# A decoder trunk's expert stage: four windows in one block, the weight chain drawn together, and the samples' work set among the tiles' rows

**Profile.** The page is one execution under the profiler, slowest core; times in us unless marked ns, Lnnn a source line. Parts: engine busy times, 40 slices in busy tenths (PEclk is TensorE's granted clock), DMA queues, the critical chain, the costliest instruction groups (busy, mean ns, idle before and its releaser), DMA issues. The chain is left out here.

```text
span 4338.8 us, 42911 instructions
## 1 busy us (share of the span) xinstructions
PE 2595.0 (60%) x12614; PEld 1464.7 (34%) x12614; DVE 2509.2 (58%) x5542; ACT 663.9 (15%) x1793; POOL 2225.1 (51%) x2244
## 2 busy tenths in 40 slices
PE   6953977747377556384764646685565233545374
PEld 2532564226233542072354305433551011111130
DVE  1228345665942975686288567824957785457502
ACT  1113111011142111112311111142111000000100
POOL 0017400024657656656775565666547655665465
PEclk8975988869669777686987778797787556677566
DMA  6515424748989999999999899999999999999998
GB/s 222 178 59 164 123 86 151 242 123 310 390 335 396 345 387 358 365 403 392 408 363 387 347 350 395 385 397 356 322 354 378 342 343 339 404 382 407 338 346 279
DMA packets 557825, 1372.44 MB, mean 316 GB/s; under 512 B 67034, under 2 KB 258787, under 8 KB 556396
## 3 DMA queue, kind: packets, MB, share of 16 engines
q0 software_dynamic: 306176, 1107.44, 66.6%
q1 hardware_dynamic: 232988, 245.48, 17.0%
q10 hardware_dynamic: 18432, 16.79, 1.1%
HBM read 1357.75 MB, written 11.95 MB: 316 GB/s over the span
## 5 line engine op out<-in xcount | busy, mean ns | idle before, releaser
L2491 POOL DMA_INDIRECT arena<-in_peer_u_dram,arena x1056 | 1041.1, 986 | 1141.2 <-DVE arena L2545 479.8
L2491 POOL DMA_INDIRECT arena<-in_peer_v_dram,arena x1056 | 1036.0, 981 | 585.8 <-issue 264.7
L2545 DVE CUSTOM_DVE_ANT_0 arena<-arena,banks 128x1024 f32<-128x1024 f32 x960 | 1123.6, 1216 | 71.6 <-DMA arena<-in_peer_u_dram,arena 52.0
L2650 PE MATMUL banks<-arena 128*32 128x512 f32 x4096 | 679.0, 796 | 400.5 <-DMA arena<-in_peer_v_dram,arena 387.9
L2650 PEld LDWEIGHTS banks<-arena 128*32 128x32 f32 x4096 | 145.4, 130 | 839.8 <-issue 836.1
L826 PE MATMUL banks<-arena 128*128 128x256 f32 (+1 forms) x1024 | 246.7, 402 | 21.0 <-PEq L816 21.0
L2202 POOL DMA_INDIRECT arena<-in_cache_sb_k_dram,arena x64 | 84.0, 1313 | 332.2 <-POOLq L2195 305.3
L826 PEld LDWEIGHTS banks<-arena 128*128 128x128 f32 x1024 | 204.1, 202 | 64.1 <-issue 33.0
L2545 DVE CUSTOM_DVE_ANT_0 arena<-arena 128x1024 f32<-128x1024 f32 (+1 forms) x96 | 114.6, 1229 | 177.3 <-DMA arena<-in_peer_u_dram,arena 175.1
L653 PE MATMUL banks<-arena 128*9 128x512 f32 x384 | 184.8, 639 | 31.7 <-PEq L651 18.2
L820 PE MATMUL banks<-arena 128*128 128x264 f32 (+1 forms) x768 | 180.6, 397 | 16.9 <-PEq L816 15.4
(11 more groups left out here) (361 smaller groups left out, 3807.6 us busy)
## 6 DMA issues: line engine op xcount, KB each, us to landing
arena<-in_w_in_dram SPq DMA_DIRECT2D x52, 1024.0 KB, 14.9
arena<-in_w_ada_dram SPq DMA_DIRECT2D x24, 2048.0 KB, 10.0
arena<-in_w_out_dram SPq DMA_DIRECT2D x24, 1024.0 KB, 13.4
arena<-in_peer_wq_dram SPq DMA_DIRECT2D x24, 1024.0 KB, 11.8
arena<-in_peer_u_dram,arena POOLq DMA_INDIRECT x1056, 7.8
arena<-in_peer_v_dram,arena POOLq DMA_INDIRECT x1056, 7.1
arena<-in_cache_sb_k_dram SPq DMA_DIRECT2D x128, 128.0 KB
arena<-in_cache_sb_v_dram SPq DMA_DIRECT2D x128, 128.0 KB
```

What stands on the lines that cost most here:

```text
L2491: pool_.indirect_dma_start(G_[g % GR][0:b.parts, :], None, tables[0 if which == "u" else 1], bass.IndirectOffsetOnAxis(ap=rows_of, axis=0) ...
L2545: vec.tensor_tensor_reduce(row, row, h, 1.0, 0.0, ALU.mult, ALU.add, b.AV[0:b.parts, n:n + 1]).then_inc(freed_by_dve, 1)
L2650: last = pe_.matmul(ps[6 + i][j * QUAD:(j + 1) * QUAD, :], DR[:, r % NDR, j, :], G_[b.of_row[4 * r + j] % GR][:, i * GBLK:(i + 1) * GBLK], ...
```

**Old kernel.**

- Median of 3 runs: 4350.94 us (4344.27 to 4359.38)
- Profiled execution: 4340.62 us, span 4338.8 us
- GpSimd busy (issue of the transfers): 2225.1 us, 51%
- VectorE busy: 2509.2 us, 58%
- TensorE busy (matmul): 2595.0 us, 60%, mean granted clock 0.757
- ScalarE busy: 663.9 us, 15%
- Transfers of `u` and `v` rows: 1056 and 1056, 1107.44 MB
- HBM traffic over the span: 316 GB/s

**Computes.**

```python
def peer_ffn(h, wq, sub_keys, u_tab, v_tab):
    ...
    def expert_block(args):
        xk, ik, gk = args
        act = jax.nn.gelu(jnp.einsum('nd,ned->ne', xk, u_tab[ik]).astype(jnp.float32), approximate=False)
        return jnp.einsum('ne,ned->nd', (gk * act).astype(v_tab.dtype), v_tab[ik])
...
    x = x + gt2 * peer_ffn(h2, peer_wq, peer_keys, peer_u, peer_v)
```

**Change tried.** The four expert windows become one block, so no engine waits for the others between them; a first step of the next window's mixers waits for the additions of the window before. The links of the weight chain follow the last dot at once instead of the first `v` rows: gelu at the step after the last dot, gates and transpose at the next, the copy at the one after. For the first tile of each unit, eight dots of the second tile (HEAD) are set between its last dot and its first `v` row. In the first expert window, the samples' sums are interleaved with the first tile's dots; in the last, the samples' dots are interleaved with the last tile's sums, and the samples' sums use other PSUM banks. The copy of the tokens to PSUM, which dots then read, and the load of the gain move to fit this order.

```diff
-COPY_AT = 5
-FROM_PSUM = 8
+HEAD = 8
+COPY_AFTER = 2
+PSUM_AFTER = 4
...
+            def after_experts(batches):
+
+                def waits(eng):
+                    def program():
+                        eng.wait_ge(added, batches)
+                        yield
+                    return program
...
-                rows = [(lo + (1 - lo) * (n // 4 + 1) / (b.n // 4), i, n, which, b) for i, (which, b, lo) in enumerate(phase) for n in range(b.n)]
+                rows = [(lo + (hi - lo) * (n // 4 + 1) / (b.n // 4), i, n, which, b) for i, (which, b, rows, lo, hi) in enumerate(phase) for n in rows]
...
+                if which == "u" and n == b.n - 1:
+                    b.begin_at = step + 1
+                if which == "u" and not b.sample and n == b.ahead + FLUSH_AFTER:
+                    b.copy_at, b.from_psum = step + COPY_AFTER, n + COPY_AFTER + PSUM_AFTER
...
+                begins = [step for step, row in enumerate(walked) if row == ("v", b, 0)][0]
+                before, other, _ = walked[begins - 1]
+                b.dots_before = 0
+                if begins - b.begin_at <= HEAD:
+                    b.turn_at = b.begin_at + 1
+                elif before == "v" and not other.sample:
+                    b.turn_at = begins + FLUSH_AFTER
+                else:
+                    b.turn_at = begins
+                    b.dots_before = owners[other.of_dot[other.n - 1]][1]
...
-                    if step == 0:
+                    if which == "v" and n == 0 and not b.sample and b.part == 0:
+                        if b.turn > 1:
+                            sp_.wait_ge(added, b.turn)
                         sp_.dma_start(GP, modulation_rows(b.l, Unit(b.l, [0]), 5 * D, 6 * D)).then_inc(gain_loaded, 16)
...
-                    if which == "v" and n == 1:
...
-                        vec.sem_inc(gated, 1)
+                    for done in batches:
+                        if step == done.begin_at + 1:
+                            vec.wait_ge(gelu_done, 1).then_inc(gelu_done, -1)
+                            w = done.AV[0:done.parts, 0:done.n]
+                            vec.tensor_tensor(w, w, done.gate, ALU.mult).then_inc(dve_own, 1)
+                            vec.wait_ge(dve_own, 1).then_inc(dve_own, -1)
...
+                            vec.sem_inc(gated, 1)
+                            if not done.sample and done.clears:
+                                vec.wait_ge(freed_by_pe, done.previous.last_by_pe)
+                                vec.memset(DR, 0.0).then_inc(cleared, 1)
...
+                    for done in batches:
+                        if not done.sample and done.hp is not None and step == done.copy_at:
+                            if not last and done.banks_left > 0:
+                                act_.wait_ge(flushed, done.banks_left)
+                            if not last and done.dots_left > 0:
...
+                        if step == done.begin_at:
+                            act_.wait_ge(dots_done, 1).then_inc(dots_done, -1)
+                            w = done.AV[0:done.parts, 0:done.n]
+                            act_.activation(w, w, ACT.Gelu).then_inc(gelu_done, 1)
+                        if not done.sample and step == done.turn_at + 1:
+                            act_.wait_ge(weights_turned, 1).then_inc(weights_turned, -1)
+                            act_.copy(WT, ps[6][:, 0:P]).then_inc(act_own, 1)
+                            act_.wait_ge(act_own, 1).then_inc(act_own, -1)
+                            if done.clears:
+                                act_.wait_ge(cleared, 1).then_inc(cleared, -1)
+                            done.diagonals = 0
...
-                        if not b.sample and n == 3:
-                            act_.wait_ge(weights_turned, 1).then_inc(weights_turned, -1)
-                            act_.copy(WT, ps[6][:, 0:P]).then_inc(act_own, 1)
-                            act_.wait_ge(act_own, 1).then_inc(act_own, -1)
-                            b.diagonals = 0
-                        while not b.sample and n >= 3 and b.diagonals < min(QUAD, n // 4 + 2):
+                        while not b.sample and step > b.turn_at and b.diagonals < min(QUAD, n // 4 + 2):
...
-                    if which == "v" and not b.sample:
-                        if t == 2:
+                    for done in batches:
+                        if not done.sample and step == done.turn_at:
                             pe_.wait_ge(gated, 1).then_inc(gated, -1)
-                            if b.turn > 0:
-                                pe_.wait_ge(flushed, b.turn)
-                            pe_.transpose(ps[6][:, 0:P], b.AV, ident).then_inc(weights_turned, 1)
+                            if done.turn > 0:
+                                pe_.wait_ge(flushed, done.turn)
+                            if done.dots_before > 0:
+                                pe_.wait_ge(freed_by_dve, done.dots_before)
+                            pe_.transpose(ps[6][:, 0:P], done.AV, ident).then_inc(weights_turned, 1)
...
-                            if r == 0 and b.turn > 0:
-                                pe_.wait_ge(flushed, b.turn)
...
                                 pe_.wait_ge(partial_sums, 1).then_inc(partial_sums, -1)
                                 for i in range(2):
-                                    last = pe_.matmul(ps[6 + i][0:NB, :], SELECT, H2S[:, i * GBLK:(i + 1) * GBLK], start=True, stop=True)
+                                    last = pe_.matmul(b.sums[i][0:NB, :], SELECT, H2S[:, i * GBLK:(i + 1) * GBLK], start=True, stop=True)
...
+        def block_of(windows):
+
             with nc.Block() as block:
...
-                        programs["pool"]()
+                    for run_pool, _ in windows:
+                        run_pool()
 
                 @block.sync
                 def _(sp):
-                    run("sp", sp_)
+                    for _, run in windows:
+                        run("sp", sp_)
...
-        window([paced(early, 35)], [], [])
+        block_of([window([paced(early, 35)], [], [])])
...
+        expert_windows = []
         for k, u in enumerate(units):
             a, b = (tile_batch(u, i) for i in range(2))
-            phases = [[("u", a, 0.0)], [("v", a, 0.0)], [("u", b, 0.0)], [("v", b, 0.0)]]
+            all_of = lambda which, b, lo=0.0, hi=1.0: (which, b, range(b.n), lo, hi)
+            phases = [[all_of("u", a)], [("u", b, range(HEAD), 0.0, 1.0)], [all_of("v", a)], [("u", b, range(HEAD, b.n), 0.0, 1.0)], [all_of("v", b)]]
             if k == 0:
                 s = sample_batch(0)
-                phases = [[("u", s, 0.0)], [("v", s, 0.0)]] + phases
+                phases = [[all_of("u", s)], [all_of("u", a), all_of("v", s, 0.3, 0.6)]] + phases[1:]
             if k < 3:
                 own = None
                 if k == 2:
                     own = Room()
                     own.u, own.m, own.normed = samples[1], rooms[1][0], None
-                window(LP.token_mixers(units[k + 1], prompt_room(units[k + 1]), own), [], phases)
+                first = [paced(LP.after_experts(Walked.batches), 1)] if k > 0 else []
+                expert_windows.append(window(first + LP.token_mixers(units[k + 1], prompt_room(units[k + 1]), own), [], phases))
             else:
                 s = sample_batch(1)
                 LS.ps[:] = ps[0:2]
-                of_sample = [paced(LS.rows_back(samples[1], rooms[1][0]), 4)] + LS.token_mixers(samples[1], rooms[1])
-                window([], [(of_sample, 0.0, 0.8)], phases + [[("u", s, 0.0)], [("v", s, 0.0)]])
+                of_sample = [paced(LS.after_lane(LP, LP.walked), 1), paced(LS.rows_back(samples[1], rooms[1][0]), 4)] + LS.token_mixers(samples[1], rooms[1])
+                expert_windows.append(window([], [(of_sample, 0.0, 0.8)], phases[:-1] + [[all_of("v", b), all_of("u", s, 0.65, 1.0)], [all_of("v", s)]]))
+        block_of(expert_windows)
```

More of the change, by code:

```diff
@@ L198, in build @@
         dots_done = sem("dots_done")
+        cleared = sem("cleared")
         gelu_done = sem("gelu_done")
@@ L2342, in after_lane @@
                 return 1, {"sp": waits(sp_), "pe": waits(pe_), "act": waits(act_), "dve": waits(vec)}
+            def after_experts(batches):
[4 more added lines that the diff above has]
+                    return program
+                return 1, {"sp": waits(sp_), "pe": waits(pe_), "act": waits(act_), "dve": waits(vec)}
             def walk(stages, number, name, eng):
@@ L2392, in lane @@
             it.modulate, it.token_mixers, it.walk, it.ps, it.walked = modulate, token_mixers, walk, ps, 0
-            it.sample_norm, it.rows_back, it.after_lane, it.stage_over = sample_norm, rows_back, after_lane, stage_over
+            it.sample_norm, it.rows_back, it.after_lane, it.after_experts, it.stage_over = sample_norm, rows_back, after_lane, after_experts, stage_over
             return it
@@ L2432, in experts @@
             for phase in phases:
```

(90 more changed lines are left out.)

**Predicted.** The prediction took the expert rows to bound the kernel where the change acts; dips filled at starts, window ends, dots-to-sums changes and the end made 90 us, less 25 us: 4350.9 - 65 = 4286 us, between 4235 and 4332 us.

**After the run.** New time over old: 0.9942, so faster.

| | before | after |
|---|---|---|
| Median | 4346.6 us (12 runs, 4335.35 to 4363.64) | 4322.75 us (12 runs, 4307.45 to 4336.94) |
| Ratio to before | | 0.9942, 95% interval 0.9925 to 0.9959 |
| Profiled execution | 4340.62 us, span 4338.8 us | 4311.65 us, span 4309.9 us |

The change is faster by 24 us, 0.58%, where 65 us were forecast; the time lies inside the stated range, near its slow end. The two profiled executions are 29 us apart, a little more than the medians.

The account below looks back on a forecast made before the run.

Parts of the forecast that it names:

- samples' lone start filled: At the samples' start (97 GB/s), whose sums would then run among dots: 20 us gained with the neighbouring slices.
- three window ends: Ends of expert windows (235 GB/s) that fall away with the separate blocks: about 10 us each, 30 us gained.
- eight dots ahead, first tiles: Four of eight changes from dots to sums: eight dots ahead hide about half of each dip, 5 us each.
- shorter chain, second tiles: The other four changes from dots to sums: only a chain shorter by a step, 2 us each.
- end: At the kernel's end, ScalarE idle 41.59 us before the samples' gelu; 16 rows moved ahead leave about 12 us gain.
- taken off: 25 us subtracted: where VectorE shares its time between dots and mixers, rows that arrive earlier only wait longer.
- each dip is worth 25 us times its missing share of 420 GB/s: Rule for dips in the expert rows' transfers between stages: filling one gains 25 us times the missing share of 420 GB/s.
- GpSimd loses time only where its buffers are held: Premise on GpSimd's 12 buffers: waits of 526.3 us for dots, 260.2 for sums, 69.2 for the choice of experts.
- in-order queues could cost 15 us a window beyond the dips: Slower case: waits stop mixers and displaced work meets the dots in four windows; about 4370 us, chance of slower 0.06.

**Why the forecast had the sign right and the size wrong.**

The main cause of the 24 us is the one block with the weight chain that came with it: a kernel with these two alone took 0.9947 of the time before (0.9926 to 0.9967), against 0.9942 for the whole change. GpSimd no longer stands 12 to 13 us at each of three window ends: before, 14.15 us passed between the last row of the first window and the next (1789.25 and 1803.40 us), and 1.24 us after. How the gain is split between the two isn't settled: the chain with four blocks took 0.9979, and the whole change with four blocks 0.996, so the block is worth 14 or 8 us, each with some 13 us of uncertainty.

The other three parts are the eight dots ahead, the samples' sums among the first tile's dots, and the samples' dots among the last tile's sums. On top of block and chain they brought 2 us together, which is within the uncertainty, where 52 us had been forecast for them. GpSimd's time from its first to its last expert row shows why so little came of them. It consists of issues, of 0.30 us between two, and of waits beyond that. In the profiled executions (sums over the 2112 issues of each timeline), it went from 3381.7 us before to 3351.4 us after: the waits fell by 96.2 us (661.2 to 565.0), but the issues grew by 65.8 us (2077.1 to 2142.9). With block and chain alone, waits and issues each fell by 11 us; so the other three parts took 85 us off the waits and put 77 us on the issues. This is in part an exchange: in the kernel before with nothing changed but the first tile's dots, which read SBUF, the issues grew by 48 us and the waits fell by 40 us, so fewer waits of GpSimd are not by themselves a gain.

By the terms of the sum (a difference of ratios times 4347 us; each carries 9 to 13 us of uncertainty, and they need not add up, since one part can take the place of another):

| term | forecast | measured |
|---|---|---|
| samples' lone start filled | 20 us | 4 us, by undoing it alone (0.995) |
| three window ends | 30 us | 14 us with the chain alone (0.9979 less 0.9947), 8 us by undoing it alone (0.996) |
| eight dots ahead, first tiles | 20 us | 10 us by undoing them alone (0.9966), but none when they went together with the samples' moves |
| shorter chain, second tiles | 8 us | 9 us for the chain of all tiles (0.9979) |
| end | 12 us | not run alone; nothing in the trace |
| taken off | -25 us | -66 us would have been needed |
| sum | 65 us | 24 us |

*That each dip is worth 25 us times its missing share of 420 GB/s.* This is the step that failed, and with it the premise that GpSimd loses time only where its buffers are held, and the 25 us that were taken off for rows that arrive earlier only to wait. A dip is worth its area only if the rows that come earlier are also used earlier, at the same cost for each row. At the samples' start they weren't. The lead, the time by which the changed kernel issues the same row earlier than the kernel before, was 19.3 us after 32 rows and 3.0 us after 160. Interleaved with the samples' sums, which hold the two PSUM banks of the tokens, the first tile's dots read the tokens from SBUF, and an issue of GpSimd during such a dot took 1.47 us in the mean, where one during a dot from PSUM takes 0.94. The tile's 128 issues took 167.0 us in place of 125.9, and the kernel before with that one change, its first tile's dots read from SBUF, was 0.24% slower (1.0003 to 1.0044), 10 us. The Trainium skill, "SBUF — State Buffer", section "Who interferes with whom", says that a VectorE instruction with two SBUF inputs contends with a GpSimd instruction that reads SBUF; the traces agree, with 1.47 us against 0.94 us for the mean issue. In addition, a buffer that held a sample's row kept GpSimd for 12.67 us (to 1097.65 us) until TensorE had summed it. So a line that the diff leaves as it was, which gives no PSUM to a tile that shares its phase with another batch, took back much of what the phase filled. The changed kernel with these dots read from PSUM was not run, so how the loss is split between the dots and the held buffers is open.

*That the window ends are worth 10 us each.* The lead did grow by 12.9, 11.5 and 12.5 us over the three ends, as forecast or more. But 8.2, 5.3 and 9.6 us of it went again within 56 to 64 rows: VectorE takes its work in order, and the first dots of a window stand behind the mixers' first steps, which begin only after the last additions and then wait for loads (14.82 and 16.89 us at a small load, the convolution weights, and 11.21 us at the samples' rows). With those weights fetched ahead of the projection's first tiles, the lead after the first two ends grew further (20.8 to 25.8 and 29.6 to 39.7 us) and the time fell to 0.9884. The same move in the kernel before brought 25 us there too, as much as in the changed one, so the late load is a cost of its own, by the ratios no part of what the change failed to gain in sum; the runs show it as the next limit at this place, and one that a forecast of the window ends should have looked for.

*That the eight dots hide half of four dips.* GpSimd's idle time over the first 48 rows of sums of the four first tiles fell, from 59.8 us to 44.4 us (summed from the issues of the two timelines; 59 to 65 us in the three runs of the changed kernel without the dots, 38 to 49 us in three others with them). This is near the 20 us forecast. But the dots have a price: the tokens' copy to PSUM comes later for the second tiles, 32 more dots read SBUF alone (255 against 223 in the changed kernel without the eight dots), and GpSimd was busy 14.7 us longer with the eight dots than without (2290.8 and 2276.1 us). The kernel with block and chain alone, without them and without the samples' moves, was as fast as the whole change; why the dots are worth nothing there, and 10 us by undoing them alone, is open within the uncertainty. The larger dips lie at the second tiles (253 GB/s in one of them before and after), where no dots are ahead and TensorE is busy with the mixers' products (25 of 25 us in that slice after).

*That the end is worth 12 us.* It was read from 41.59 us in which ScalarE was idle before the samples' gelu. That idle is not the bottleneck's: GpSimd went on issuing, with one wait of 2.69 us. The last 33 rows take 45.0 us before (4275.26 to 4320.24 us) and 46.1 us after, and the lead went from 33.4 to 28.9 us over the last 96. This move was not undone by itself. The idle before that gelu is 34.91 us after:

```profile
4279.37 1.28 ACT L2622 ACT_TABLE_LOAD   x1 [34.91 <-ACTq L2620]
```

*That in-order queues could cost 15 us a window beyond the dips, the way to a slower kernel.* They took back a part of the leads, 5 to 10 us at an end, but never more than the dips had given.

**What to carry to other kernels.**

A dip in the transfer rate is worth its area only if the engine that uses the data can go on earlier as well, and if each transfer still costs the same: here 96 us of waits went and 66 us of issue time came. Before a bubble is filled, read in the trace what the consumer's in-order queue does next, and when the loads for that are issued. When a schedule is interleaved, look at what else the second lane holds, here the PSUM banks whose loss put the dots' operands into SBUF and made the issues of a tile's rows slower (167.0 us in place of 125.9). One small load moved ahead of three large ones in its queue gave 25 us, as much as the whole reordering.

**What the runs showed of the hardware.**

GpSimd's issue of an indirect transfer takes 0.94 us in the mean while VectorE multiplies SBUF with PSUM, and 1.47 us, often 1.99 us, while it multiplies SBUF with SBUF, although the dot itself takes nearly the same time, 1215 and 1223 ns. In this timeline of the changed kernel each issue lasts through most of two dots, and the rows come 2.3 us apart in place of 1.24:

```profile
990.37 1.22 DVE L2584 CUSTOM_DVE_ANT_0 arena<-arena 128x1024 f32<-128x1024 f32 x1
990.41 1.99 POOL L2528 DMA_INDIRECT arena<-in_peer_u_dram,arena  x1 [0.30 <-issue]
...
992.71 1.99 POOL L2528 DMA_INDIRECT arena<-in_peer_u_dram,arena  x1 [0.30 <-issue]
...
995.00 1.98 POOL L2528 DMA_INDIRECT arena<-in_peer_u_dram,arena  x1 [0.30 <-issue]
```

A load of 24 KB (48 x 128 values) that is issued behind three tiles of weights (1 MB each), while rows of experts keep the DMA engines busy (412 GB/s from 1815 to 1840 us), was used 21 us after its issue (1822.17 to 1843.55 us); its place in the order of issue was worth 25 us of the kernel's time (ratio 0.9942 by that move alone in the kernel before).
